# Turning rows into columns through memory and VectorE instead of through TensorE, in a hybrid decoder step

## The diff under test

Rows leave for memory and come back as broadcasts; GpSimd's reduction, nine products ahead of head 0 and the decode products are gone from their engines. The sample token's state is held transposed (value feature on partitions, key feature along the row), so that C·q is a multiply and a sum along the row.

```diff
+        cols_d = nc.dram_tensor("cols_d", (1, 2 * HEADS * OWN), F32, kind="Internal").ap()
+        gates_d = nc.dram_tensor("gates_d", (1, 3 * HEADS), F32, kind="Internal").ap()
+        kq_d = nc.dram_tensor("kq_d", (1, 2 * C2), F32, kind="Internal").ap()
...
+            k_row, q_row = (kq_row.rearrange("q (p j h) -> q j h p", j=2, h=HEADS)[:, j] for j in range(2))
...
# SyncE
+            sp.dma_start(c_dec, st_c).then_inc(dec_loaded, 16)
             for r in range(2 * NR, NPIECE):
                 piece(r)
                 kind, m, _ = PIECE_OF[r]
                 if (kind, m) == ("o", 1):
+                    sp.wait_ge(rows_done, 1)
+                    sp.dma_start(cols_d[:, 0:HEADS * OWN].rearrange("o (h c) -> (o h) c", h=HEADS), ig_row[:, 0:OWN]).then_inc(cols_out, 16)
+                    sp.dma_start(cols_d[:, HEADS * OWN:].rearrange("o (h c) -> (o h) c", h=HEADS), mrows[:, OWN:2 * OWN]).then_inc(cols_out, 16)
+                    sp.dma_start(rows_d.rearrange("o (h c) -> (o h) c", h=HEADS), mrows[:, 0:OWN]).then_inc(rows_out, 16)
+                    sp.wait_ge(outer_done, NPRE)
+                    sp.dma_start(n_row[:].rearrange("p h d -> p (h d)"), st_nr.to_broadcast([P, C2])).then_inc(kq_in, 16)
+                    sp.wait_ge(xp_lo_done, KT * (NPRE + 1))
+                    sp.wait_ge(cols_out, 32)
+                    sp.dma_start(rows_c[:].rearrange("p j c -> p (j c)"), cols_d.to_broadcast([P, 2 * HEADS * OWN])).then_inc(cols_in, 16)
+                    sp.wait_ge(rows_out, 16)
+                    sp.dma_start(rows_b[:].rearrange("p h c -> p (h c)"), rows_d.to_broadcast([P, HEADS * OWN])).then_inc(rows_in, 16)
+                    sp.wait_ge(dec_exp, 1)
+                    sp.dma_start(gates_d.rearrange("o (h i) -> (o h) i", h=HEADS), dec_in).then_inc(gates_out, 16)
+                    sp.wait_ge(kq_copied, 2)
+                    sp.dma_start(kq_d.rearrange("o (p c) -> (o p) c", p=P), kq_cols.rearrange("p j h -> p (j h)")).then_inc(kq_out, 16)
+                    sp.wait_ge(gates_out, 16)
+                    sp.dma_start(cols[:, TT * HEADS:TT * HEADS + 3 * HEADS], gates_d.to_broadcast([P, 3 * HEADS])).then_inc(dgates_in, 16)
+                    sp.wait_ge(kq_out, 16)
+                    sp.dma_start(kq_row[:], kq_d.to_broadcast([P, 2 * C2])).then_inc(kq_in, 16)
                     unit_done(sp, AT["v", HEADS - 1])
                     sp.dma_start(ub[:, :, WH - 2:WH], st_conv).then_inc(dec_loaded, 16)
-                    sp.dma_start(c_dec, st_c).then_inc(dec_loaded, 16)
# GpSimd
-            pool.partition_all_reduce(sq[:], diag_v[:].rearrange("p h d -> p (h d)"), P, bass.bass_isa.ReduceOp.add).then_inc(vbc_done, 1)
# TensorE
-            pe.wait_ge(rows_done, 1)
-            pe.wait_ge(dec_x_done, 1)
-            pe.wait_ge(row_r, 1)
-            for i in range(TT):
-                pe.matmul(b4[:, 4 * i:4 * i + 4], rows[:, i * P:(i + 1) * P], ident[:, 0:HEADS], start=True, stop=True)
-            for i in range(TT):
-                pe.matmul(b4[:, 20 + 4 * i:24 + 4 * i], mrows_all[:, OWN + i * P:OWN + (i + 1) * P], ident[:, 0:HEADS], start=True, stop=True)
-            pe.matmul(b4[:, 8:20], ones, dec_x_all, start=True, stop=True).then_inc(cols_done, 1)
...
-                    pe.wait_ge(cols_copied, 1)
...
-                if h == 0:
-                    pe.wait_ge(dec_ready, 1)
-                    for g in range(HEADS):
-                        pe.matmul(b5[:, g:g + 1], c_dec[:, g, :], qf[:, g, DEC:DEC + 1], start=True, stop=True)
-                    pe.matmul(b5[:, 4:8], ones, nq_dec, start=True, stop=True).then_inc(dec_num, 1)
# ScalarE
+                if h == HEADS - 1:
+                    evacuated(act, AT["k", h])
+                    for j, tile in enumerate((kf, qf)):
+                        act.activation(kq_cols[:, j, :].rearrange("p (h o) -> p h o", o=1), tile[:, :, DEC:DEC + 1], ACT.Copy).then_inc(kq_copied, 1)
...
-                act.activation(d_abs, b5[:, 4:8], ACT.Abs).then_inc(dec_abs, 1)
# VectorE
+            def v_input(h):
+                evacuated(v, AT["v", h])
+                st(v.tensor_tensor(v_in[:, h:h + 1], vf[:, h, DEC:DEC + 1], dec_cols[:, h, 1:2], ALU.mult))
+                st.settle()
+                ins = v.scalar_tensor_tensor(out=c_dec[:, h, :], in0=k_row[:, h, :], scalar=v_in[:, h:h + 1], in1=c_dec[:, h, :], op0=ALU.mult, op1=ALU.add)
...
+            v.wait_ge(cols_in, 16)
+            for j, start in enumerate((0, TT * HEADS + 3 * HEADS)):
+                part = rows_c[:, j].rearrange("p (c l) -> p c l", l=P)
+                st(v.tensor_tensor(part, part, ident.rearrange("p (o l) -> p o l", o=1).to_broadcast([P, TT * HEADS, P]), ALU.mult))
+                st.settle()
+                v.tensor_reduce(cols[:, start:start + TT * HEADS].rearrange("p (i h) -> p h i", i=TT), rows_c[:, j].rearrange("p (h i l) -> p h i l", h=HEADS, i=TT),
+                                AX.X, ALU.add).then_inc(cols_ready, 1)
+            v.wait_ge(dgates_in, 16)
+            v.wait_ge(dec_loaded, 48)
+            evacuated(v, AT["k", HEADS - 1])
+            st(v.tensor_tensor(c_dec, c_dec, dec_cols[:, :, 0:1].to_broadcast([P, HEADS, P]), ALU.mult))
...
+            v.wait_ge(kq_in, 32)
+            for h in range(HEADS):
+                v_input(h)
             unit_done(v, AT["v", HEADS - 1])
-            v.tensor_tensor(diag_v[:], ident.rearrange("p (o d) -> p o d", o=1).to_broadcast([P, HEADS, P]),
-                            vf[:, :, DEC:DEC + 1].to_broadcast([P, HEADS, P]), ALU.mult).then_inc(diag_ready, 1)
...
             def decode_state():
-                v.wait_ge(vbc_done, 1)
-                st(v.tensor_tensor(diag_v[:], sq[:].rearrange("p (h d) -> p h d", h=HEADS),
-                                   ks_dec.rearrange("p (h o) -> p h o", o=1).to_broadcast([P, HEADS, P]), ALU.mult))
-                st.settle()
-                v.tensor_tensor(c_dec, c_dec, diag_v[:], ALU.add).then_inc(dec_ready, 1)
+                v.wait_ge(dec_ready, 1)
+                st(v.tensor_tensor(dec_prod[:, 0], n_row[:], q_row, ALU.mult))
+                st(v.tensor_tensor(dec_prod[:, 1], k_row, q_row, ALU.mult))
+                st.settle()
+                st(v.tensor_reduce(nk_sum, dec_prod[:], AX.X, ALU.add))
+                st.settle()
+                st(v.tensor_tensor(dec_prod[:, 0], c_dec, q_row, ALU.mult))
+                st(v.tensor_tensor(nk_sum, nk_sum, dec_cols[:, :, 0:2].rearrange("p h j -> p j h"), ALU.mult))
+                st.settle()
+                st(v.tensor_reduce(d_num, dec_prod[:, 0], AX.X, ALU.add))
+                st(v.tensor_tensor(d_rec, nk_sum[:, 0], nk_sum[:, 1], ALU.add))
+                st.settle()
+                st(v.scalar_tensor_tensor(out=d_abs, in0=d_rec, scalar=-1.0, in1=d_rec, op0=ALU.mult, op1=ALU.max))
+                st.settle()
```

More of the change, by code:

```diff
@@ L140, in last_in_bank, with trunk @@
     return None
-def trunk(nc, x_pre, x_tok, x_own, mem_x, mem_tok, w_kv, w_st, head0, head1, head2, head3, mats_d, kvb_d, st_conv, st_c, st_n, st_m, kc_d, vc_d,
+def trunk(nc, x_pre, x_tok, x_own, mem_x, mem_tok, w_kv, w_st, head0, head1, head2, head3, mats_d, kvb_d, st_conv, st_c, st_n, st_nr, st_m, kc_d, vc_d,
           y, o_fin, o_mk, o_mv):
@@ L216, in trunk @@
             rows_b = tensor(two, "rows_b", [P, HEADS, OWN])
+            rows_c = tensor(two, "rows_c", [P, 2, HEADS * OWN])
         with ExitStack() as two:
@@ L240, in trunk @@
             vf = tensor(three, "vf", [P, HEADS, W])
-            diag_v = tensor(three, "diag_v", [P, HEADS, P])
+            n_row = tensor(three, "n_row", [P, HEADS, P])
+            kq_row = tensor(three, "kq_row", [P, P * 2 * HEADS])
+            dec_prod = tensor(three, "dec_prod", [P, 2, HEADS, P])
+            k_row, q_row = (kq_row.rearrange("q (p j h) -> q j h p", j=2, h=HEADS)[:, j] for j in range(2))
         with ExitStack() as three:
@@ L284, in trunk @@
         dec_n = cut(1)[0:HEADS, :]
-        dec_x_all = cut(3 * HEADS)
-        dec_x = dec_x_all[0:HEADS, :]
+        v_in = cut(HEADS)
+        kq_cols = cut(2 * HEADS).rearrange("p (j h) -> p j h", j=2)
+        nk_sum = cut(2 * HEADS).rearrange("p (j h) -> p j h", j=2)
         ks_dec = cut(HEADS)
-        nq_dec = cut(HEADS)
+        d_num = cut(HEADS)
         mx = cut(3 * 4).rearrange("p (i t) -> p i t", i=4)
@@ L313, in trunk @@
         gemm_done, evac_a, evac_v = sems("gemm_done evac_a evac_v")
-        f_ready, ls_done, m0_copied, rows_done, dec_pre, dec_exp, dec_x_done = sems(
-            "f_ready ls_done m0_copied rows_done dec_pre dec_exp dec_x_done")
-        cols_done, cols_copied, diag_ready, vbc_done, dec_ready = sems("cols_done cols_copied diag_ready vbc_done dec_ready")
+        f_ready, ls_done, m0_copied, rows_done, dec_pre, dec_exp = sems(
+            "f_ready ls_done m0_copied rows_done dec_pre dec_exp")
+        cols_out, cols_in, cols_ready, gates_out, dgates_in, kq_copied, kq_out, kq_in, dec_ready = sems(
```

(66 more changed lines are left out.)

## The computation

```python
def mlstm_chunk(carry, inp):
    C, n, m = carry
    q, k, v, ig, lf = inp
    b = jnp.cumsum(lf, axis=-1)
    dmat = jnp.where(causal, b[..., :, None] - b[..., None, :] + ig[..., None, :], -jnp.inf)
    inter = b + m[..., None]
    m_row = jnp.maximum(inter, jnp.max(dmat, axis=-1))
    w = jnp.einsum('bhld,bhsd->bhls', q, k) * jnp.exp(dmat - m_row[..., None])
    g = jnp.exp(inter - m_row)
    num = g[..., None] * jnp.einsum('bhvd,bhld->bhlv', C, q) + jnp.einsum('bhls,bhsv->bhlv', w, v)
    den = g * jnp.einsum('bhd,bhld->bhl', n, q) + jnp.sum(w, axis=-1)
    h = num / jnp.maximum(jnp.abs(den), jnp.exp(-m_row))[..., None]
    ...
    C_new = decay[..., None, None] * C + jnp.einsum('bhs,bhsv,bhsd->bhvd', s, v, k)
    n_new = decay[..., None] * n + jnp.einsum('bhs,bhsd->bhd', s, k)
```

## Baseline

| | before |
|---|---|
| time, median of 3 runs | 615.44 us (615.17 to 680.39) |
| the profiled execution | 614.99 us, span 613.2 us |
| span of the eight cores | 611.5 to 613.2 us |
| TensorE (PE) busy | 602.2 us, 98% |
| VectorE (DVE) busy | 367.4 us, 60% |
| ScalarE (ACT) busy | 282.2 us, 46% |
| GpSimd (POOL) busy | 149.4 us, 24% |
| chain that ended last | PE 97%, DMA 1%, DVE 1% |

### One profiled run, no edit

The page is one execution under the profiler, slowest core; times in us unless marked ns, Lnnn a source line. Parts: engine busy times, 40 slices in busy tenths (PEclk is TensorE's granted clock), DMA queues, the critical chain, the costliest instruction groups (busy, mean ns, idle before and its releaser), DMA issues.

```text
span 613.2 us, 11250 instructions; the slowest of 8 cores (611.5 to 613.2 us)
## 1 busy us (share of the span) xinstructions
PE 602.2 (98%) x4540; PEld 593.2 (97%) x4540; DVE 367.4 (60%) x703; ACT 282.2 (46%) x525; POOL 149.4 (24%) x140
## 2 busy tenths in 40 slices
PE   8999999999999999999999999999999999999994
PEld 7999999999999999999999977999999999999994
DVE  4655674553668048877687866586555555565551
ACT  5734253241545135655465554356445445453451
POOL 0000000100001020101279400283434434333330
PEclk8999999999999999999999999999999999999998
DMA  8996263431003215544795943285655555556632
GB/s 257 284 337 218 87 187 132 138 86 54 1 1 104 70 21 168 168 152 146 205 298 173 268 144 137 70 240 174 199 179 176 192 183 175 188 192 204 206 105 69
DMA packets 26228, 97.88 MB, mean 160 GB/s; under 512 B 3516, under 2 KB 3648, under 8 KB 24640
## 3 DMA queue, kind: packets, MB, share of 16 engines
q1 hardware_dynamic: 25736, 96.10, 49.7%
q10 hardware_dynamic: 440, 1.06, 0.6%
HBM read 93.45 MB, written 3.70 MB: 158 GB/s over the span
## 4 chain that ended last, share of the span: by engine, by line
PE 97%; DMA 1%; DVE 1%; ACT 0%; issue 0%; DVEq 0%; SPq 0%
PE gb L582 63%; PE gb L594 8%; PE gb L595 8%; PE gb L596 8%; PE side L616 2%; PE side L919 1%; PE gb L635 1%; PE side L582 1%; DMA kvp<-head 1%; PE side L594 0%; PE side L595 0%; PE side L596 0%; PE side L635 0%; DVE gained L1929 0%; PE side L823 0%; PE side L899 0%
## 5 line engine op out<-in xcount | busy, mean ns | idle before, releaser
L1011 ACT ACTIVATE w_hi<-w_raw 128x1024 fp32r<-128x1024 f32 x129 | 136.0, 1057 | 103.8 <-PE gb L582 98.3
L1392 DVE TENSOR_TENSOR w_lo<-w_raw,w_hi 128x1024 fp32r<-128x1024 f32 x128 | 166.4, 1306 | 11.9 <-ACT w_hi L1011 11.5
L582 PE MATMUL gb<-xn_hi,w_hi 128*128 128x258 f32 (+1 forms) x584 | 165.9, 285 | 0.0
L582 PE MATMUL gb<-xn_lo,w_hi 128*128 128x258 f32 (+1 forms) x584 | 164.0, 281 | 0.0
L582 PE MATMUL gb<-xn_hi,w_lo 128*128 128x258 f32 (+1 forms) x576 | 163.6, 284 | 0.0
L582 PEld LDWEIGHTS gb<-xn_lo,w_hi 128*128 128x128 f32 x584 | 110.2, 189 | 0.1
L582 PEld LDWEIGHTS gb<-xn_hi,w_hi 128*128 128x128 f32 x584 | 109.8, 188 | 0.1
L582 PEld LDWEIGHTS gb<-xn_hi,w_lo 128*128 128x128 f32 x576 | 108.4, 188 | 0.0
L594 PE MATMUL gb<-wkv_hi,xp_hi 128*128 128x352 f32 (+1 forms) x300 | 97.1, 324 | 0.0
L595 PE MATMUL gb<-wkv_hi,xp_lo 128*128 128x352 f32 (+1 forms) x300 | 96.1, 320 | 0.0
L596 PE MATMUL gb<-wkv_lo,xp_hi 128*128 128x352 f32 (+1 forms) x300 | 95.5, 318 | 0.0
(11 more groups left out here) (310 smaller groups left out, 1076.0 us busy)
## 6 DMA issues: line engine op xcount, KB each, us to landing
w_raw<-w_st SPq DMA_DIRECT2D x129, 512.0 KB, 4.6
x_raw<-x_pre SPq DMA_DIRECT2D x13, 512.0 KB, 9.4
tok<-x_tok SPq DMA_DIRECT2D x6, 1024.0 KB, 12.5
w_raw<-w_kv SPq DMA_DIRECT2D x5, 512.0 KB, 12.0
kvp<-head SPq DMA_DIRECT2D x2, 640.0 KB, 8.2
x<-x_own SPq DMA_DIRECT2D x1, 1040.0 KB, 15.9
tok<-x_tok SPq DMA_DIRECT2D x2, 512.0 KB, 10.6
tok<-mem_tok SPq DMA_DIRECT2D x1, 1024.0 KB, 6.9
```

The source lines that it names most:

```text
L582: mm = pe.matmul(out, a, b, start=first and i == 0, stop=last and i == len(pairs) - 1)
L1011: act.activation(w_hi[:, r % NS, :], w_raw[:, i % NR, :], ACT.Copy).then_inc(w_hi_done, 1)
L1392: v.tensor_tensor(w_lo[:, r % NS, :], w_raw[:, i % NR, :], w_hi[:, r % NS, :].bitcast(F32), ALU.subtract).then_inc(w_lo_done, 1)
```

## Expected

The prediction took TensorE, busy for 98% of the span, as the bound: 2.5 us leave it, about 2.1 us go to waiting for hn, about 0.5 us is kept, giving 614.9 us, range 613.0 to 616.6.

## On the chip

The edit hardly moved the run time (+0.39%).

| | before | after |
|---|---|---|
| time, median | 615.41 us (8 runs) | 617.67 us (8 runs) |
| ratio to before | | 1.0039, 95% interval 1.0025 to 1.0053 |
| the profiled execution | 614.99 us, span 613.2 us | 617.22 us, span 615.4 us |
| span of the eight cores | 611.5 to 613.2 us | 613.8 to 615.4 us |

A forecast was written before the change was run, and what follows sets the result against it.

The forecast's parts named there:

- TensorE loses 1.55 us of column products and 1.0 us of decode products: Around head 0's start, small column products with their copy (1.55 us) and decode products (about 1.0) leave TensorE: 2.5 us.
- The broadcasts land before v ends: Ahead of head 0, SyncE's broadcasts should land before the v products end, so that VectorE can begin head 0 earlier.
- column extraction and three of the four value updates fall into the k and v products: This VectorE work, with the state's decay, falls where VectorE sits idle for about 14 us, and costs nothing.
- VectorE begins head 0 at 221.9: VectorE can begin head 0 at about 221.9 instead of 225.02, some 3.1 us earlier.
- the prediction's second sign of a slower end: Broadcast row lands after v's end: head 0 runs 2 to 4 us late on VectorE, kernel takes about 618 us.
- At 0.68 us for 128x512 the new steps take 4.4 us: VectorE between gate and wmat: multiplies, reductions and small steps take 4.4 us against 1.4, so qg ends near 231.0 as before.
- TensorE waits about 2.1 us for hn, partly already for qg, and 0.5 us is kept: In head 0 TensorE comes 2.5 us earlier but hn does not; it waits about 2.1 us, keeping about 0.5.
- the strided reads make those steps twice as long: Strided reads of broadcast k and q double VectorE's steps: head 0 runs 2 to 4 us late, kernel about 618 us.

## Review

### Why the prediction was wrong

The main cause of the outcome, 617.67 us against 615.41: VectorE's new steps for the sample token, put ahead of the products that TensorE needs in head 0, read k and q with a step of 32 bytes and last 5.88 us; TensorE waits 1.6 us for `wmat` and `qg`, which follow them on VectorE, and 1.7 us for `hn`. In or after these waits its clock fell to 1.2 GHz for 3.4 us in ten of sixteen profiled cores, which costs about 1.5 us more where it comes after the second. With VectorE's new steps left out, the kernel took 0.9943 of the time of before, with all the traffic through memory still in.

- "TensorE loses 1.55 us of column products and 1.0 us of decode products." Right: with VectorE's steps left out, TensorE's stretch from the end of head 0's o products to the scores of head 1 was 2.66 us shorter than before. (The column products are five in the source, not nine; no term hangs on it.)
- "The broadcasts land before v ends, column extraction and three of the four value updates fall into the k and v products, VectorE begins head 0 at 221.9." The start was right: VectorE began at 222.03 (225.02 before), and the extraction cost nothing. The landing was not: on the slowest core the row came at 218.8, about 0.3 us after v, and all four updates ran after that, between 219.04 and 221.2. It cost nothing, as VectorE got the gate only at 222.03. So the prediction's second sign of a slower end, the row landing after v, came true without the delay it was to bring.
- "At 0.68 us for 128x512 the new steps take 4.4 us." This is the step that failed. The price came from a row of before with its numbers side by side in memory; the new operands step by 32 bytes, and the multiplies took 1.18 to 1.22 us, the steps 5.88. With k and q first copied so that they lay side by side, the same steps took 4.38 us, the estimate to 0.02, and the kernel took 616.27 us against 617.37 on the same chip. The Trainium skill states, in SBUF — State Buffer, section Door 1: The DMA port swizzle, that SBUF has 16-byte cachelines, that consecutive accesses within a line run at full bandwidth, and that four f32 numbers is how far one can step for free. The trace agrees in direction: at 32 bytes, eight numbers, 1.2 us instead of 0.69, a factor of 1.7; at 4 bytes none.
- "TensorE waits about 2.1 us for hn, partly already for qg, and 0.5 us is kept." The mechanism was right, the size was not: it waited 1.6 us for qg and 1.7 for hn. Of the 2.5 us taken off TensorE nothing was kept: on a core whose clock stayed up the stretch from o's end to the scores of head 1 was 24.14 us against 23.01. With the rows side by side it was 22.6, that is the half microsecond (0.4) that was forecast.
- The clock was missing from the sum. The prediction counted a wait as costing only its own length. With seven products without use in the two waits, `hn` came when it had come, no core fell to the lower clock in head 0, and the kernel took 616.0 us against 617.37: 1.4 us. It also keeps the kernel with copied rows above the 614.9 us forecast: 616.27, with four of eight cores at 1.2 GHz for 3.4 us behind the wait for `hn`. In TensorE: Matmul & The Clock Gate, Part 1, the Trainium skill puts it as "the default state is throttled, and activity releases the throttle". The traces agree for head 0: there the clock fell to half only in or after waits, and stayed up in all sixteen cores when these were filled with work.
- The range ended at 616.6 us and should have held the side that the prediction itself named, "the strided reads make those steps twice as long", at about 618 us. It was in plain sight in the diff, in the order of the letters of one rearrange; it was only held to be unlikely. That 618 lies so near 617.67 is partly luck: it stands for VectorE being 2 to 4 us late, and VectorE was 1.6 us late (`qg` at 232.20 instead of 230.62), with the clock, which had no price in the prediction, making up the rest. An estimate from the filled waits, 1.0017 times 615.41, is 616.5 us: without the fall of the clock the time would just have stayed in the range.

What stays open: which cores fall to the lower clock. In two profiles of the changed kernel they were six cores and four, and not the same. Two of these ten had a longer first wait, behind a late landing of `st_conv`; among the others, with equal waits, no row tells those that fell from those that did not. Nor was it tried to put VectorE's new steps behind `qg`, or to restore the decode products to TensorE alone.

### What to carry to other kernels

Price a vector operation by a row with the same step between its numbers, not only the same size: read every rearrange of a new operand down to its innermost step in bytes. When work moves off the busiest engine onto one that is "60% busy", add it up in the stage where it lands: here VectorE had 14 us idle during the k and v products and no gap to speak of in head 0, and the part of the work that fell into head 0 cost more than TensorE had been spared. And on TensorE two waits of 1.6 and 1.7 us may cost their length and the clock behind them; a stretch of halved clock showed in no wait table here, only in the granted clock and in the spacing of the products (0.21 us instead of 0.12).

### What the runs showed of the hardware

- A step of 32 bytes between f32 numbers: VectorE's multiply of 128x512 took 1.18 to 1.22 us instead of 0.69, its multiply-add of 128x128 with one such operand 0.46 instead of 0.35, ScalarE's copy of 128x1024 2.25 instead of 1.05.
- One such operand (n times q, 1.18 us) costs nearly what two cost (k times q, 1.22 us).
- A write of 4 KB took 14.5 us to land in pieces of 4 bytes and 6.1 us in pieces of 32 bytes, each issued while other transfers were under way. Why the 512 KB broadcast behind the write in small pieces also took 10.6 us instead of 4.7 was not followed up.
- Waits of 1.6 and 1.7 us with 7.7 us of products between them were followed by 3.4 us at 1.2 GHz in eight of fourteen cores; a first wait of 2.2 and of 2.4 us, on the other two, had the fall inside it; one wait of 1.7 us alone was followed by it in four of eight; filled waits, with 0.3 us left (1.0 on one core), in none of sixteen.
